# Router products and row transposes between the k groups of a section, not in a row behind the unit

## The edit

`h1_tile` and `route_tile`, which issued eight transposes or eight products each in a row, become `h1_part` and `route_part`, which issue those of one k. In chunks 1 to 3 the second section of a unit is issued k group by k group, and behind each group's three products stand the router product of k of one tile and the transpose of k of the next tile. The waits stand at the first k, and for the products at every fourth.

```diff
-            def h1_tile(c, t):
-                pe.wait_ge(s_h1, c * TPC + t + 1)
-                if t >= 1:
-                    pe.wait_ge(s_h1tc, (c * TPC + t) * 2)
-                transpose_tile(hres[:, t, :], s_h1t)
-
-            def route_tile(c, t):
-                pe.wait_ge(s_h1tc, (c * TPC + t + 1) * 2)
+            def h1_part(c, t, k):
+                if k == 0:
+                    pe.wait_ge(s_h1, c * TPC + t + 1)
+                    if t >= 1:
+                        pe.wait_ge(s_h1tc, (c * TPC + t) * 2)
+                mm = nc.tensor.transpose(tp[k // 4][:, k % 4, :], hres[:, t, k * P:(k + 1) * P], ident[:])
+                if k % 4 == 3:
+                    mm.then_inc(s_h1t, 1)
+
+            def route_part(c, t, k):
+                if k % 4 == 0:
+                    pe.wait_ge(s_h1tc, (c * TPC + t) * 2 + k // 4 + 1)
                 tile = (c * TPC + t)
-                dst = logits[:, bass.ds(tile * NE, NE)]
-                for k in range(KT):
-                    mm = nc.tensor.matmul(dst, h1t[:, k, :], wr[:, k, :], start=(k == 0), stop=(k == KT - 1))
-                mm.then_inc(s_log, 1)
+                mm = nc.tensor.matmul(logits[:, tile * NE:(tile + 1) * NE], h1t[:, k, :], wr[:, k, :],
+                                      start=(k == 0), stop=(k == KT - 1))
+                if k == KT - 1:
+                    mm.then_inc(s_log, 1)
+
+            def router_part(c, j, k):
+                if 3 <= j < 7:
+                    route_part(c - 1, j - 3, k)
+                if 2 <= j < 6:
+                    h1_part(c - 1, j - 2, k)
...
-                        section(slot, which, sct).then_inc(s_sec[sct], 1)
+                        if which == 1 and not first:
+                            for k in range(KT):
+                                mm = section(slot, which, sct, ks=range(k, k + 1))
+                                if k == KT - 1:
+                                    mm.then_inc(s_sec[sct], 1)
+                                router_part(c, j, k)
+                        else:
+                            section(slot, which, sct).then_inc(s_sec[sct], 1)
...
-                    if not first:
-                        if 3 <= j < 7:
-                            route_tile(c - 1, j - 3)
-                        if 2 <= j < 6:
-                            h1_tile(c - 1, j - 2)
```

## The computation

```python
h = layer_norm(x, ln_in_g, ln_in_b)
mix = hybrid_mixer(h, w_in, ...)          # h @ w_in (1024 x 2048), pool and conv heads, @ w_out
h = layer_norm(ALPHA * h + mix, ln1_g, ln1_b)
probs = softmax(h @ w_router)             # 1024 x 16: the router
# ... top-1 group, top-2 experts, blocks of 128 rows per expert
ffn = expert_block(...)                   # silu(xb @ w1[e]) * (xb @ w3[e]) @ w2[e]
h = layer_norm(ALPHA * h + ffn, ln2_g, ln2_b)
```

## Baseline

| | before |
|---|---|
| time, median of 3 runs | 1337.76 us (1336.32 to 1340.6) |
| the profiled execution: time, span | 1336.75 us, 1335.0 us |
| mean granted clock of TensorE | 0.996 |
| TensorE (PE) busy | 1300.8 us, 97% |
| weight loads of TensorE (PEld) busy | 1085.9 us, 81% |
| VectorE busy | 992.4 us, 74% |
| ScalarE busy | 512.5 us, 38% |
| TensorE in the chain that ended last | 87% |

### Profiler output for the unedited kernel

One profiled execution on the slowest core, in us unless ns is written; L12 is line 12 of the kernel. 1 busy time (PEld: TensorE's weight loads), 2 busy tenths in 40 slices (PEclk: granted clock), 3 DMA queues, 4 the chain that ended last, 5 costly groups with the idle time before them and its releaser, 6 DMA issues.

```text
span 1335.0 us, 20324 instructions
## 1 busy us (share of the span) xinstructions
PE 1300.8 (97%) x6286; PEld 1085.9 (81%) x6287; DVE 992.4 (74%) x1382; ACT 512.5 (38%) x568; POOL 522.9 (39%) x555
## 2 busy tenths in 40 slices
PE   5999999999999999999999999999999999999995
PEld 5888888887888888887788888888888888888884
DVE  7769687798769984788777776665775677877574
ACT  3423234322432233333545444333433454443351
POOL 2002111121111110021666665656656556665655
PEclk9999999999999999999999999999999999999998
DMA  9625734655465445545777774563564555666421
GB/s 273 179 84 169 216 123 150 221 173 159 143 210 183 133 152 174 206 158 203 272 264 260 275 259 173 196 219 137 169 212 175 184 182 207 239 236 229 154 71 65
DMA packets 162860, 249.88 MB, mean 187 GB/s; under 512 B 19137, under 2 KB 91329, under 8 KB 162817
## 3 DMA queue, kind: packets, MB, share of 16 engines
q1 hardware_dynamic: 118624, 154.15, 35.1%
q0 software_dynamic: 30656, 78.03, 16.5%
q10 hardware_dynamic: 13536, 17.13, 3.9%
HBM read 218.26 MB, written 64.62 MB: 212 GB/s over the span
## 4 chain that ended last, share of the span: by engine, by line
PE 87%; DVE 7%; DMA 2%; issue 2%; POOL 1%; ACT 0%; SPq 0%; POOLq 0%; DVEq 0%; ACTq 0%
PE acc L530 27%; PE acc L532 27%; PE acc L531 27%; PE tp L578 3%; PE aux L839 1%; PE logits L612 1%; DVE ring_lo L1205 1%; DVE tp L1253 1%; DVE ring_lo L1260 1%; DMA b_in<-in_ln_in_b 1%; DMA stage<-in_w_in 0%; DMA hrow<-h_scratch 0%; POOL small L1837 0%; PE logits L658 0%; DMA xg<-h_scratch,gat_now 0%
## 5 line engine op out<-in xcount | busy, mean ns | idle before, releaser
L530 PE MATMUL acc<-ring_hi 128*128 128x512 f32 (+1 forms) x800 | 308.2, 385 | 2.7 <-DVE ring_lo L1260 1.6
L532 PE MATMUL acc<-ring_hi,ring_lo 128*128 128x512 f32 (+1 forms) x800 | 305.4, 382 | 0.0
L531 PE MATMUL acc<-ring_lo,ring_hi 128*128 128x512 f32 (+1 forms) x800 | 305.4, 382 | 0.0
L530 PE MATMUL acc<-ring_hi,xt_hi 128*128 128x512 f32 x648 | 256.3, 396 | 1.4 <-issue 1.2
L532 PE MATMUL acc<-ring_hi,xt_lo 128*128 128x512 f32 x648 | 252.8, 390 | 0.0
L531 PE MATMUL acc<-ring_lo,xt_hi 128*128 128x512 f32 x648 | 252.5, 390 | 0.0
L530 PEld LDWEIGHTS acc<-ring_hi 128*128 128x128 f32 x800 | 151.3, 189 | 32.8 <-DVE ring_lo L1260 2.4
L532 PEld LDWEIGHTS acc<-ring_hi,ring_lo 128*128 128x128 f32 x800 | 151.2, 189 | 28.8
L531 PEld LDWEIGHTS acc<-ring_lo,ring_hi 128*128 128x128 f32 x800 | 151.4, 189 | 28.1
L1684 DVE TENSOR_TENSOR ring_lo<-stage_x,ring_hi 128x2048 fp32r<-128x2048 f32 x60 | 160.6, 2716 | 0.2
L1837 POOL TENSOR_TENSOR small<-small 128x1 f32<-128x1 f32 x31 | 47.4, 1530 | 270.0 <-DVE small L1219 270.0
(11 more groups left out here) (279 smaller groups left out, 1935.9 us busy)
## 6 DMA issues: line engine op xcount, KB each, us to landing
stage_x<-in_exp_w SPq DMA_DIRECT2D x64, 1024.0 KB, 6.2
stage<-in_w_in SPq DMA_DIRECT2D x64, 512.0 KB
stage<-in_exp_w SPq DMA_DIRECT2D x32, 1024.0 KB
stage<-in_w_out SPq DMA_DIRECT2D x32, 512.0 KB
h_scratch<-hres POOLq DMA_DIRECT2D x16, 512.0 KB, 3.0
sum_scratch<-hres ACTq DMA_DIRECT2D x16, 512.0 KB, 2.9
hrow<-in_x POOLq DMA_DIRECT2D x12, 512.0 KB, 4.5
h_scratch<-hrow POOLq DMA_DIRECT2D x12, 512.0 KB, 3.5
```

The costliest lines, as they stand in the source:

```text
L530: nc.tensor.matmul(dst, w_hi, x_hi, start=start, stop=False)
L531: nc.tensor.matmul(dst, w_hi, x_lo, start=False, stop=False)
L532: return nc.tensor.matmul(dst, w_lo, x_hi, start=False, stop=stop)
```

## Expected

The prediction took TensorE to bound chunks 1 to 3; nine savings of 0.34 us, 3.1 us in all, with units 2 and 6 unchanged and no new waits, gave 1334.7 us, range 1331.5 to 1338.5.

## On the chip

The kernel needs nearly the same time, 0.17% more.

| | before | after |
|---|---|---|
| time, median of 22 runs each | 1337.88 us (1335.91 to 1340.6) | 1340.38 us (1337.73 to 1343.31) |
| the profiled execution's span | 1335.0 us | 1338.9 us |
| mean granted clock of TensorE | 0.996 | 0.995 |
| TensorE busy | 1300.8 us | 1301.3 us |
| VectorE busy | 992.4 us | 993.4 us |

The change makes the kernel slower by 0.17%: the ratio is 1.0017, 95% interval 1.0011 to 1.0024. That is small, but it is the wrong side of the forecast.

What follows compares the result with a forecast made beforehand.

Steps and rivals of the forecast that it cites:

- What is saved on TensorE moves the end one for one: Chunks 1 to 3: TensorE is busy 97% of the span and 87% of the chain, so savings or costs move the end equally.
- No new waits: Chunks 1 to 3: a tile's rows are ready at 476.8, wanted some 12 us later; its copy ends before the next section.
- Eight pairs of a router product and a transpose take 2.29 us: Units 3, 4 and 5 of three chunks: alternating costs 2.29 us against the row's 2.63, saving 3.1 us over nine tiles.
- Units 2 and 6: Units with only transposes or only products beside their second sections: put at no change in time.
- The strongest way to a slower kernel: At 120 seams, where 15 pay today, the first long product costs 0.09 us more: 9.5 us added, less 3.1, 1344 us.
- The largest chance, 0.63: Whole kernel: chance 0.63 of a time within 0.3%, against 0.26 for faster and 0.11 for slower by over 0.3%.

## Review

### Why the prediction was wrong

The forecast was 1334.7 us, no change or a little faster; measured were 1340.38 against 1337.88 us, ratio 1.0017.

The main cause: in unit 6 the change puts the router's products ahead of the signal that ends the section, and not behind it. ScalarE's copy and then VectorE's work start from that signal, and VectorE has no slack from there to the residual that frees TensorE's banks. From that section's last product TensorE now has 36.97 us of work to the place where it needs the banks, and had 38.57 us; VectorE needs 37.9 us from the copy to the residual in both. So TensorE waits 1.8 us for the residual in each of chunks 1 and 2, where before it waited 0.2 us in all. With unit 6's products alone put back behind the unit the wait fell to 0.2 us and the kernel took 1336.66 us; with unit 6 alone changed in the kernel before, both waits were there and it took 1342.1 us (the kernel before beside them: 1337.83 us).

Point by point:

- *What is saved on TensorE moves the end one for one, since it is busy 97% and its products follow each other without gaps.* This step failed. An engine without gaps can still be just in time for another. The chain of waits of the kernel before left TensorE at unit 6's signal in chunks 1 and 2 and came back to it 70 and 39 us later, mainly through VectorE; VectorE's share of 7% of the chain stood on the page, and the forecast put it at nothing. The row behind unit 6, 1.81 us, lay off the path: it filled TensorE's time while VectorE worked.
- *No new waits, since the rows and their copies are ready long before they are wanted.* Right for what the moved instructions wait for; TensorE does not wait at any of them. But it looked only at the inputs of what was moved. What was moved also changed what stands ahead of the section's end signal, and who waits for that was not asked.
- *Eight pairs of a router product and a transpose take 2.29 us, as in the tail, where the row takes 2.63, 0.34 us saved for each of nine tiles.* Right in kind, mis-sized: between 512-column products eight pairs took 2.39 us, so 0.23 us are saved, 2.1 us in all and not 3.1.
- *Units 2 and 6, which have only transposes or only products, no change.* Each of them costs TensorE 0.08 to 0.09 us a chunk more, 0.5 us in all. For unit 6 it was the signal, not this cost, that mattered.
- *The strongest way to a slower kernel: each first long product behind a small one costs 0.09 us more, at 120 places, 1344 us.* It did not happen: TensorE's own work fell by 1.6 us.
- *The largest chance, 0.63, on a time within 0.3% of the kernel before.* The measured 0.17% lies there, but by luck: a saving about half as large as forecast was outweighed by two waits and a fall of the clock, together 4.8 us in the profiled execution, which the forecast did not have.

The Trainium skill, Perfetto Trace Analysis, Optimization Strategy, advises to find the gaps of the most-contended engine, to see which semaphore each waits on, and to make that dependency start sooner. This case agrees from the other side: with the dependency started 1.60 us later in TensorE's stream, a step of 0.52 us became 2.18 us.

What stays open: how many of the executions have the fall of the clock that cost 1.5 us in the profiled one; and whether the version with unit 6 left as it was is truly faster than the kernel before (ratio 0.9991, interval 0.9982 to 1.0). In its profiled execution, the slowest of eleven, TensorE gave the saving back in a wait of 1.7 us behind a transfer of weights that took 8.09 us and not 6.38.

### What to carry to other kernels

When work is moved ahead of a signal, ask who waits for the signal, not only what the moved work waits for. A row of work behind a signal may be the cover under which another engine catches up; the chain of waits shows it where it leaves the busy engine, even when that engine shows no idle time. Interleave where the next engine has slack (here units 3 to 5), and signal first where it has none (here unit 6).

### What the runs showed of the hardware that was not expected

A short wait was followed by a cost nearly as large as itself. After a wait of 1.8 us in the kernel after, the granted clock of TensorE fell from 1.00 to 0.50 for a stretch, and 512-column products started 0.43 us apart and not 0.227, with TensorE busy all the time; by 287.5 us it was at 1.00 again. That came after one of two such waits in each of the two profiles that have them, in chunk 1 in one and in chunk 2 in the other, and nowhere in chunks 1 to 3 of the two profiles without them. What decides after which wait it comes is not shown. The Trainium skill, TensorE: Matmul & The Clock Gate, What's actually happening, knows two levels, 1.2 and 2.4 GHz, and says that activity releases the throttle; the trace agrees with the levels (0.50 and 1.00).

The same pair of small products costs more between long products than among its like: 0.299 us between groups of 512-column products, 0.286 us in the tail's pairs. A lone transpose costs 0.12 us between long products and 0.11 us in a row, a lone router product 0.237 us against 0.226 us. So here interleaving saved time on TensorE only where products and transposes alternate (2.39 us against 2.63 us for eight of each); alone, between long products, either costs more than in its row.
